# Gathered rows beside a recurrence: the dots' second operand in PSUM, and every v row divided by columns between TensorE and VectorE

## The diff under test

Beside a recurrence, H is copied by ScalarE into banks 6 and 7 (tile 0 once the scores have left them, tile 1 when tile 0's dots are done), and dots from row 42 on read it there. Every v row is now used by both engines: TensorE sums its columns 0 to 511 in bank 5, VectorE its columns 512 to 1023 in SBUF; ScalarE makes a diagonal for every v row, and a slot comes free when both have read it. Since bank 5 is taken, the recurrence's chain writes its read-out to bank 4, step by step, and VectorE adds it in each step instead of once for each unit.

```diff
-    shares = Shares(2 if beside is None or len(beside.units) < len(UNITS) else 3)
+    shares = Shares(2, halves=beside is not None)
+    mine = slice(HALF_D if shares.halves else 0, D)
+    sum_banks = (5,) if shares.halves else SUM_BANKS
...
     def on_tensor(self, m):
         _, table, n = row_of(m)
-        return table == 1 and n % self.every == 1
+        return table == 1 and (self.halves or n % self.every == 1)
+
+    def on_vector(self, m):
+        return self.halves or not self.on_tensor(m)
...
-        HP = c.two[0:2] if in_banks else (H[:, 0, :], H[:, 1, :])
+        HP = c.two[0:2] if in_banks else (c.two[3], c.two[3])
...
-                    for half in range(2):
-                        ins = pe.matmul(c.ps[SUM_BANKS[half]][:], diag[:, k % DIAGS, :],
-                                        ring[:, m % slots_n, half * HALF_D:(half + 1) * HALF_D], start=(n == 1), stop=(n == LAST))
+                    for half, bank in enumerate(sum_banks):
+                        ins = pe.matmul(c.ps[bank][:], diag[:, k % DIAGS, :],
+                                        ring[:, m % slots_n, half * HALF_D:(half + 1) * HALF_D], start=(n == first), stop=(n == LAST))
...
+                def norm_in_banks(t):
+                    for half in range(2):
+                        ins = act.copy(c.ps[6 + half], H[:, t, half * HALF_D:(half + 1) * HALF_D])
+                    ins.then_inc(normed_out, 1)
...
+                if not in_banks:
+                    act.wait_ge(scores_out, len(PARTS))
+                    norm_in_banks(0)
                 for p in range(2, len(PARTS)):
+                    if not in_banks and p == 4:
+                        yield place_of(0, 0, SLOTS - 1) + 0.5
+                        act.wait_ge(used, shares.vector_upto[place_of(0, 0, SLOTS - 1)])
+                        norm_in_banks(1)
...
-                    dve.tensor_tensor_reduce(out=ring[:, m % slots_n, :], in0=ring[:, m % slots_n, :], in1=H[:, t, :] if m < COPIED else HP[t],
+                    slot, normed = ring[:, m % slots_n, :], HP[t] if copied else H[:, t, :]
+                    dve.tensor_tensor_reduce(out=slot, in0=slot, in1=normed, scale=1.0, scalar=0.0, op0=ALU.mult, op1=ALU.add,
...
-                        dve.scalar_tensor_tensor(SUM[t], ring[:, m % slots_n, :], weight[:, t, n:n + 1], SUM[t],
+                        dve.scalar_tensor_tensor(SUM[t][:, mine], ring[:, m % slots_n, mine], weight[:, t, n:n + 1], SUM[t][:, mine],
                                                  ALU.mult, ALU.add).then_inc(used, 1)
...
-                    elif shares.on_tensor(m - slots_n):
-                        pool.wait_ge(tensor_used, shares.tensor_upto[m - slots_n])
                     else:
-                        pool.wait_ge(used, shares.vector_upto[m - slots_n])
+                        if shares.on_tensor(m - slots_n):
+                            pool.wait_ge(tensor_used, shares.tensor_upto[m - slots_n])
+                        if shares.on_vector(m - slots_n):
+                            pool.wait_ge(used, shares.vector_upto[m - slots_n])
...
                 for k in range(2):
                     for h in range(2):
-                        cols = slice(k * SEQ + n * CH, k * SEQ + (n + 1) * CH)
-                        ins = pe.matmul(c.ps[5][side(h), cols], SS[side(h), n, k, :], RPs[side(h), cols], start=True, stop=True)
-            ins.then_inc(self.read_out, 1)
+                        to, cols = READ + (n % 2) * 64 + k * CH, slice(k * SEQ + n * CH, k * SEQ + (n + 1) * CH)
+                        ins = pe.matmul(c.ps[4][side(h), to:to + CH], SS[side(h), n, k, :], RPs[side(h), cols], start=True, stop=True)
+                ins.then_inc(self.moved, 1)
...
                 dve.tensor_tensor(SS[:, n + 1], c.ps[4][:, (n % 2) * P:(n % 2 + 1) * P].rearrange("p (a b) -> p a b", a=2),
-                                  view(self.Gs, [NC // 2 * 64, 2], [1, 64], off=n * 64), ALU.add).then_inc(self.stepped, 1)
+                                  view(self.Gs, [NC // 2 * 64, 2], [1, 64], off=n * 64), ALU.add)
+                read = view(self.YPs, [SEQ, 2], [1, CH], off=n * CH)
+                dve.tensor_tensor(read, read, c.ps[4][:, READ + (n % 2) * 64:READ + (n % 2 + 1) * 64].rearrange(
+                    "p (a b) -> p a b", a=2), ALU.add).then_inc(self.stepped, 1)
```

More of the change, by code:

```diff
@@ L446 @@
 COPIED = 24
+COPIED_BESIDE = 42
 GROUP = 2
@@ L494, with __init__ @@
 class Shares:
-    def __init__(self, every):
-        self.every = every
+    def __init__(self, every, halves=False):
+        self.every, self.halves = every, halves
         rows = range(ROWS)
@@ L501, in __init__ @@
         self.tensor_upto = list(accumulate(int(self.on_tensor(m)) for m in rows))
-        self.vector_upto = [m + 1 - n for m, n in enumerate(self.tensor_upto)]
+        self.vector_upto = list(accumulate(int(self.on_vector(m)) for m in rows))
     def on_tensor(self, m):
         _, table, n = row_of(m)
-        return table == 1 and n % self.every == 1
+        return table == 1 and (self.halves or n % self.every == 1)
+    def on_vector(self, m):
+        return self.halves or not self.on_tensor(m)
 class PeerRoom:
@@ L709, in tensor @@
                     t, _, n = row_of(m)
-                    if n == 1:
+                    first = 0 if shares.halves else 1
+                    if n == first:
                         pe.wait_ge(sums_out, t) if t else pe.wait_ge(scores_out, 5)
@@ L875, in dot @@
                     dve.wait_ge(landed[m % slots_n], 16 * (m // slots_n + 1))
-                    if in_banks and m in (COPIED, place_of(1, 0, 0)):
+                    copied = m >= (COPIED if in_banks else COPIED_BESIDE)
+                    if m in (COPIED if in_banks else COPIED_BESIDE, place_of(1, 0, 0)):
                         dve.wait_ge(normed_out, t + 1)
-                    dve.tensor_tensor_reduce(out=ring[:, m % slots_n, :], in0=ring[:, m % slots_n, :], in1=H[:, t, :] if m < COPIED else HP[t],
-                                             scale=1.0, scalar=0.0, op0=ALU.mult, op1=ALU.add,
+                    slot, normed = ring[:, m % slots_n, :], HP[t] if copied else H[:, t, :]
+                    dve.tensor_tensor_reduce(out=slot, in0=slot, in1=normed, scale=1.0, scalar=0.0, op0=ALU.mult, op1=ALU.add,
                                              accum_out=dots[:, t, n:n + 1]).then_inc(used, 1)
@@ L917, in weighted @@
                                 dve.wait_ge(scores_out, len(PARTS))
-                        dve.tensor_scalar(SUM[t], ring[:, m % slots_n, :], weight[:, t, n:n + 1], None,
+                        dve.tensor_scalar(SUM[t][:, mine], ring[:, m % slots_n, mine], weight[:, t, n:n + 1], None,
                                           ALU.mult).then_inc(used, 1)
@@ L933, in finish @@
                         dve.wait_ge(step, n)
-                    for half in range(2):
+                    if shares.halves:
+                        ins = dve.tensor_copy(acc[:, t, 0:HALF_D], c.ps[sum_banks[0]][:])
+                    for half in range(0 if shares.halves else 2):
                         cols = slice(half * HALF_D, (half + 1) * HALF_D)
@@ L960, in vector @@
                 for m in range(ROWS):
-                    if not shares.on_tensor(m):
+                    if shares.on_vector(m):
                         yield m
@@ L967, in vector @@
                         dot(t, n, m)
-                    elif not shares.on_tensor(m):
+                    elif shares.on_vector(m):
                         dve.wait_ge(weighed, (t * SLOTS + n) // WIDTH + 1)
@@ L1566 @@
 CHAIN = 44
+READ = 2 * P
 PACE = ((16, 64, 0.6), (64, 500, 1.0))
@@ L1750 @@
                "x_added", "w_done", "w_out", "z_done", "z_out", "ub", "ub_out", "yr", "r_out", "y_added", "q_done", "q_out",
-               "own_step", "zeroed", "moved", "stepped", "read_out", "chain_step", "unit_out")
+               "own_step", "zeroed", "moved", "stepped", "unit_out")
     Q_BANKS = (3, 0, 1, 2)
@@ L1794, in begin @@
          self.ub_out, self.yr, self.r_out, self.y_added, self.q_done, self.q_out, self.own_step, self.zeroed, self.moved,
-         self.stepped, self.read_out, self.chain_step, self.unit_out) = sems
+         self.stepped, self.unit_out) = sems
         self.peer_projected, self.peer_queries_out, self.peer_scored, self.peer_scores_out = projected, queries_out, scored, scores_out
@@ L1980, in tensor_chain @@
                         to = (n % 2) * P + k * 64
-                        ins = pe.matmul(c.ps[4][side(h), to:to + 64], MTs[side(h), k * NC // 2 + n, :], SS[side(h), n, k, :],
-                                        start=True, stop=True)
-                ins.then_inc(self.moved, 1)
+                        pe.matmul(c.ps[4][side(h), to:to + 64], MTs[side(h), k * NC // 2 + n, :], SS[side(h), n, k, :],
+                                  start=True, stop=True)
                 for k in range(2):
                     for h in range(2):
```

(22 more changed lines are left out.)

## What the kernel has to compute

```python
expert = e1 * N_KEYS + e2
gate = jax.nn.softmax(score, axis=-1)
act = jax.nn.gelu(jnp.einsum("thkd,td->thk", pu[expert], tc), approximate=False) * gate
return jnp.einsum("thk,thkd->td", act.astype(pv.dtype), pv[expert])
```

## Where the time went without the edit

| | before |
|---|---|
| time, median of 3 | 6200.35 us (6198.36 to 6217.0) |
| the profiled execution's own time | 6233.35 us |
| its span in the profile | 6231.6 us |
| PE (TensorE matmul) busy | 3960.6 us (64%) |
| DVE (VectorE) busy | 3845.3 us (62%) |
| POOL (GpSimd) busy | 2860.3 us (46%) |
| ACT (ScalarE) busy | 776.6 us (12%) |
| granted clock of TensorE, mean | 0.743 of full speed |
| HBM read | 1569.46 MB, 253 GB/s over the span |

### Profiler output for the unedited kernel

How to read it: one execution, slowest core, us unless ns; L and a number is a source line. 1 busy time by engine, 2 the same in 40 slices (tenths; PEclk the granted TensorE clock), 3 DMA queues, 4 the chain that set the end, 5 groups by cost and what they waited for, 6 DMA issues and landing times. The chain is left out here.

```text
span 6231.6 us, 66861 instructions
## 1 busy us (share of the span) xinstructions
PE 3960.6 (64%) x24492; PEld 2133.5 (34%) x24492; DVE 3845.3 (62%) x7464; ACT 776.6 (12%) x1745; POOL 2860.3 (46%) x2578
## 2 busy tenths in 40 slices
PE   6486566766658566776756777766455567555455
PEld 3235433332423433332543444435111134331111
DVE  1711777765270867865168877665878634488775
ACT  0101111110110111110021111101000011110001
POOL 0200367667020566765026656552666620056665
PEclk9678767777868777777876667678767685677777
DMA  3432688889253788987258888775999940279998
GB/s 104 126 120 94 237 303 328 312 312 336 88 153 128 278 313 305 337 300 273 95 215 287 290 288 283 268 261 207 364 373 374 370 178 12 105 289 372 373 371 330
DMA packets 497508, 1581.67 MB, mean 254 GB/s; under 512 B 51476, under 2 KB 106856, under 8 KB 492848
## 3 DMA queue, kind: packets, MB, share of 16 engines
q0 software_dynamic: 368640, 1342.34, 59.2%
q1 hardware_dynamic: 128560, 235.27, 11.4%
HBM read 1569.46 MB, written 7.96 MB: 253 GB/s over the span
## 5 line engine op out<-in xcount | busy, mean ns | idle before, releaser
L715 PE MATMUL banks<-ring,diag 128*128 128x512 f32 x2392 | 1701.6, 854 | 955.4 <-DMA ring<-in_l_pv,idx_u 559.4
L1006 POOL DMA_INDIRECT ring<-in_l_pu,idx_u x768 | 798.8, 1040 | 1255.7 <-DVE idx_u L871 843.3
L715 PEld LDWEIGHTS banks<-ring,diag 128*128 128x128 f32 x2392 | 559.8, 256 | 1843.4 <-issue 1789.2
L1006 POOL DMA_INDIRECT ring<-in_l_pv,idx_u x768 | 797.3, 1038 | 441.2 <-issue 205.8
L1006 POOL DMA_INDIRECT ring<-in_peer_u,idx_u x512 | 591.1, 1154 | 850.8 <-DVE idx_u L871 619.3
L1006 POOL DMA_INDIRECT ring<-in_peer_v,idx_u x512 | 605.2, 1182 | 297.5 <-issue 130.2
L878 DVE CUSTOM_DVE_ANT_0 ring<-ring,Hp 128x1024 f32<-128x1024 f32 x512 | 621.5, 1216 | 150.7 <-DMA ring<-in_peer_u,idx_u 144.0
L878 DVE CUSTOM_DVE_ANT_0 ring<-ring,banks 128x1024 f32<-128x1024 f32 x464 | 561.0, 1211 | 120.6 <-DMA ring<-in_l_pu,idx_u 71.6
L922 DVE SCALAR_TENSOR_TENSOR acc<-ring,weight,acc 128x1024 f32<-128x1024 f32 x420 | 536.9, 1278 | 104.3 <-DMA ring<-in_peer_v,idx_u 51.9
L786 ACT ACTIVATE diag<-c_ident,weight 128x128 f32<-128x128 f32 x598 | 234.8, 400 | 2550.0 <-PE banks L715 1491.5
L878 DVE CUSTOM_DVE_ANT_0 ring<-ring,Hf 128x1024 f32<-128x1024 f32 x304 | 369.0, 1215 | 49.5 <-DMA ring<-in_l_pu,idx_u 48.4
(11 more groups left out here) (445 smaller groups left out, 5720.8 us busy)
## 6 DMA issues: line engine op xcount, KB each, us to landing
fb_normed<-in_l_mod_w SPq DMA_DIRECT2D x12, 2048.0 KB
w_out_first<-in_l_mod_w SPq DMA_DIRECT2D x12, 2048.0 KB
ring<-in_l_pq SPq DMA_DIRECT2D x10, 2048.0 KB, 12.1
KV<-v_scratch SPq DMA_DIRECT2D x64, 256.0 KB, 17.4
w_in_first<-in_w_in SPq DMA_DIRECT2D x8, 1544.0 KB, 6.7
wb<-in_w_in SPq DMA_DIRECT2D x8, 1544.0 KB, 6.7
pre_first<-in_l_w_in SPq DMA_DIRECT2D x8, 1536.0 KB, 9.8
kept_inputs<-pair_rows SPq DMA_DIRECT2D x12, 1024.0 KB
```

The costliest lines, as they stand in the source:

```text
L715: ins = pe.matmul(c.ps[SUM_BANKS[half]][:], diag[:, k % DIAGS, :], ring[:, m % slots_n, half * HALF_D:(half + 1) * HALF_D], start=(n == 1) ...
L1006: pool.indirect_dma_start(out=ring[:, m % slots_n, :], out_offset=None, in_=(u, v)[table], in_offset=bass.IndirectOffsetOnAxis(ap=idx_u[:, ...
```

## On the chip

Run time went up by 0.52%.

| | before | after |
|---|---|---|
| time, median of 10 | 6207.97 us (6192.14 to 6218.41) | 6240.25 us (6222.26 to 6253.76) |
| ratio | | 1.0052, 95% interval 1.0037 to 1.0066 |
| profiled execution | 6233.35 us | 6232.06 us |

They show how each stage works, but a stage's length in one execution can be off by as much as the effect: outside the five stages of rows the two traces differ by 7 us only, so most of those 25 us probably lie in the stages of before.

A forecast was written before the change was run, and what follows sets the result against it. The prediction took GpSimd's issues, not memory, to set the pace beside a recurrence. It summed -80 us (first two stages) and +45 us (third) to -35 us from 6200 us: 6165 us, 8 times in 10 between 6085 and 6250.

The forecast's parts named there:

- the -80 us that were forecast for the first two stages: In the two stages with three units, faster GpSimd issues were to save 40 us each, 80 us together.
- That H in PSUM shortens GpSimd's issues: Beside a recurrence, dots with their second operand in PSUM bring an issue from 1.16 to some 1.04 us, 61 us less a stage.
- The 538 ns that the prediction takes off an operation: VectorE's half row was put at 1279 - 538 = 741 ns, 190 us a stage for 256 of them.
- That two thirds of it come through: In the first two stages a third of the 61 us is given back for new waits, leaving -40 us each.
- That TensorE has the same columns in the first two stages, so the same work: In the two stages with three units TensorE keeps the same columns, while VectorE gets 26 us more work.
- The third stage, +45 us: In the six-unit stage TensorE's products grow from 269.3 to 404 us, VectorE loses only 27 us; net +45 us.
- That the faster issues help absorb TensorE's columns in that stage: In the third stage, idle time and faster issues absorb most of TensorE's extra 135 us, leaving +45 us.
- The way to a slower kernel that the forecast named: Issues don't get faster, the third stage's 135 us come nearly whole, TensorE waits for ScalarE: 6270 us; slower given 0.26.

## Afterwards

### Why the prediction was wrong

**The main cause.** The change is slower because of the third stage, the one with six units, and there because of two parts together: TensorE's added columns and H's move into PSUM. With the rows' part of the change in that stage alone the kernel took 1.0064 of before, on the chip where the whole change took 1.0059; with it in the two other stages alone 1.0007. With H left in SBUF in the third stage, and everything else as changed, it took 1.0017, so some two thirds of the loss go with H's move; with H in PSUM and TensorE's columns there as many as before, it took 1.0027 (1.0004 to 1.0049). TensorE sets the pace of that stage: the change made it busy for 777 us of it instead of 689, while the relief went to GpSimd, which wasn't holding the stage up. What the -80 us that were forecast for the first two stages would have paid for never came. By what way H in PSUM costs time stays open.

**That H in PSUM shortens GpSimd's issues: right, and of no use.** The prediction took an issue from 1.16 to 1.04 us, or 61 us off a stage; in the first stage the mean over 512 issues went from 1.165 to 1.038 us. The Trainium skill says in SBUF — State Buffer, "SBUF: two separate sides", that VectorE with two SBUF inputs and GpSimd contend for a shared port pair. The trace agrees in direction, by those 0.13 us. (The 538 ns that the prediction takes off an operation it calls half of the difference between 1024 and 512 columns; 1218 - 680 is the whole. The result is right: a half row took 742 ns.)

**That two thirds of it come through: the step that failed.** GpSimd looked like the pace of the first two stages, because busy and "issue" time together filled all but 15% of its time. The forecast was -40 us in each, -80 together; they became 10 and 9 us shorter in the first pair of profiles, and 11 and 1 us shorter on another chip, where the other kernel had the recurrence's chain changed and nothing else. With the dots put back in SBUF and an issue of 1.19 us the two stages took 855 and 864 us; with the short issues they took 864 and 859 us on the same chip, in the kernel that leaves the third stage's rows as before. The time went into waits for slots: in 650 us of the first stage the waits other than "issue" rose from about 97 to 171 us. A queue with a fixed number of slots hides this: when the consumers set the pace, an issuing engine that is slow uses up its idle time and looks fully used.

**That TensorE has the same columns in the first two stages, so the same work: wrong in time.** Its busy time there rose from 579 and 575 to 619 and 622 us, with as many matmuls of the same size. The products of the v rows make 31 and 34 us of that (351 and 343 to 382 and 377 us). If each stretch of them is multiplied by the clock granted in it, they rose from 245 and 246 to 257 and 257 us at full speed: those 12 us, some 16 at the clock of 0.71, go with runs of two matmuls in place of runs of four, 550 against 490 ns each at the full clock. In all kernels measured with whole products these two stages stood at 245 to 247 us with runs of four and at 256 to 263 with runs of two. Most of the rest is the clock, which fell from 0.74 and 0.76 to 0.71. With the dots back in SBUF it was 0.70 and 0.71 as well, with the recurrence's chain alone changed 0.73 and 0.75; so it fell with the halved rows, and by what way isn't shown.

**The third stage, +45 us: right in sign, too high, and not for the stated reasons.** TensorE's products there were forecast to rise by 135 us and rose by 103 (271.0 to 374.3 us over all of them), at a clock of 0.73 against 0.70; its busy time in the stage rose by 87 us. Of that 20 us reached the stage's length in the first pair of profiles, and 23 us on one chip between the kernel with the recurrence's chain alone changed and the whole change (976 and 999 us); its idle time took the rest, which fell from 276 to 208 us. Two runs show who holds the stage: with TensorE's product cut to half its columns it took 946 us, with VectorE's part cut to half 1005 us, against 984 and 999 us with both whole. The measured stages don't add up to the measured time: -19 and +20 us make nothing, and the medians differ by 32 us. The profiled execution of before lies 25 us above its median and that of after 8 us below its own, which is this gap; so no stage's length here is known to better than some 10 or 20 us, and the ratios carry the argument.

**That the faster issues help absorb TensorE's columns in that stage: the opposite was measured.** With H left in SBUF there, and all else changed, the ratio fell from 1.0055 (the mean of the two measured) to 1.0017, some 24 us, and the stage took 960 us with issues of 1.19 us. With H in PSUM and all v rows halved it took 984, 999, 1002 and 1005 us in four kernels, with H in SBUF and as many TensorE columns 974 and 960. With TensorE's columns as many as before, H's place showed no difference: 974 us with it in PSUM, 964, 976 and 966 us with it in SBUF. So in the stage's length the loss shows only where both come together.

| third stage | length, us | TensorE busy, us | clock | busy x clock | not busy, us |
|---|---|---|---|---|---|
| before | 965 | 689 | 0.70 | 483 | 276 |
| recurrence's chain alone changed | 976 | 687 | 0.69 | 474 | 289 |
| H in PSUM, TensorE's columns as before | 974 | 708 | 0.69 | 488 | 266 |
| whole change | 985 | 777 | 0.73 | 567 | 208 |
| whole change, again | 999 | 791 | 0.72 | 569 | 208 |
| rows' part in this stage alone | 1002 | 786 | 0.73 | 574 | 216 |
| VectorE's part cut to 256 columns | 1006 | 792 | 0.72 | 570 | 214 |
| all dots from SBUF | 974 | 766 | 0.74 | 567 | 208 |
| H in SBUF in this stage | 961 | 758 | 0.74 | 561 | 203 |

In the six kernels that halve every v row TensorE idles 203 to 216 us of this stage, and its busy time times the clock is the same within 3%; most of the spread in length is spread in busy time. Part of that is the clock. With H in SBUF 195 and 196 of the 512 product matmuls took over 1050 ns and 291 and 289 under 700; with H in PSUM 215 to 229 and 262 to 273. The medians of the two kinds are the same everywhere, 592 and 1061 ns, so the matmuls aren't slowed one by one by VectorE's reading from PSUM; more of them fall under the lower clock. But this makes the products only 5 to 13 us shorter (367 and 370 against 374 to 379 us), of a difference of some 24 us. The Trainium skill, TensorE: Matmul & The Clock Gate, "What's actually happening", states that the throttled clock is the default and that activity releases it. The run with half the product agrees: less work, and 0.61. Why dots from PSUM should lower the clock isn't settled, and neither is it shown that the clock is the cause and not the companion of a changed order of waits: in a stage without a recurrence, which no run changed, it lay between 0.70 and 0.75 with no more than 10 us of difference in length. The table's kernels ran on four chips, and 0.01 in a clock is its rounding.

**What stays open besides.** What TensorE's added columns cost alone, with H in SBUF, isn't told from nothing: 1.0003 with all dots from SBUF and 1.0017 with those of the third stage, against 1.0013 for the recurrence's chain alone. H in PSUM with TensorE's old number of columns gave 1.0027, with an interval of 0.0045, which excludes neither the chain's 1.0013 nor much of the whole loss. The chain's own cost, 1.0013 (0.9991 to 1.0036), isn't told from zero. The way to a slower kernel that the forecast named, that four diagonals make TensorE wait for ScalarE, wasn't tried with more diagonals; in the trace the weight loads of the products waited 8.5 us for a diagonal in 900 us of the third stage (before 2.7), too little for the loss there, and 22.8 us in 650 us of the first (before none), which may be a part of why the first two stages gained so little.

### What to carry to other kernels

Where an engine fills a ring and others empty it, "busy plus issue" near the whole span doesn't make the filler the pace: ask what a slot waits for at its end, and take the work of one consumer away before believing it. Relief for an engine that doesn't hold the slots pays for nothing: here GpSimd got 66 to 75 us less to do in a stage, and the first two became some 10 us shorter. Two parts of a change that each cost nothing clear alone can cost 0.5% together, so measure them together as well as apart. And look at TensorE's time as busy time times granted clock besides its busy time: with as many matmuls of the same size it rose by 7 and 8% in the first two stages, by a lower clock and by shorter runs.

### What the runs showed of the hardware

- The granted clock fell with the work in this kernel: with TensorE's product cut from 512 to 256 columns it fell from 0.71 and 0.73 to 0.60 and 0.61 in the three stages, and the recurrence's 32x32 products, which weren't touched, took 237 ns in the mean where they had taken 226. In the third stage all 512 product matmuls were busy 374.3 us with whole and 257.4 us with half columns: 117 us came off, of the 187 that half would be.
- The two levels of TensorE's clock, 2.4 and 1.2 GHz, seem to show in single instructions: of 500 matmuls of 128x512 in the first stage of the kernel before, 258 took under 700 ns, 210 over 1050 ns and 32 something between.
- Matmuls of 128x512 back to back in a run of four took 490 ns each at the full clock and 938 at the half, in a run of two 550 and 1025 ns.
- An indirect DMA's issue took 1.150 to 1.195 us in the mean of a stage's 512 with dots of two SBUF operands beside it, and 1.035 to 1.048 us in the same kind of stage with the dots' second operand in PSUM and every v row halved.
- The kernel before took 6207.97, 6239.67, 6242.54 and 6208.6 us in the four sets of runs, a spread as large as the effect studied. Ratios to the kernel before on the same chip agreed (1.0052 and 1.0059); times did not (6240.25 and 6282.07 us).
